# Hybrid attention and delta-net block: keys and own queries scaled by 1 / rms as they are read out of PSUM

### What is the reference?

```python
h = rms_norm(x, norm_mix_g)
a_q, a_k, a_v, d_qkv, d_z, d_beta, d_alpha = split(h @ w_in)
q, k = rms_norm(a_q, q_g), rms_norm(a_k, k_g)          # per head of 64
a_out = rms_norm(band_attention(q, k, a_v, rel_bias), att_g)
d_q, d_k, d_v = split(silu(causal_conv(d_qkv)))
o = gated_delta_rule(l2norm(d_q), l2norm(d_k), d_v, d_beta, d_alpha)   # triangular solve per chunk
x = x + concat([a_out, rms_norm(o) * silu(d_z)]) @ w_out
x = x + swiglu(rms_norm(x))
```

### Which lines change?

K is read out on VectorE as a product with RB, and so are the own queries; ScalarE's plain copies go. With that, EPS_ROWS and every product with it go. The sums of a K tile are taken at the third weight step (k == 2) inside the next K unit and no longer after the DQ unit between them. The first Gram product of the delta-net keys stands one weight step later. The five slots of the solve take 7, 6, 5, 5 and 8 of its 31 steps, where they took 8, 6, 5, 5 and 7.

```diff
-SOLVE_AT = {SOLVE_FROM: (0, 8), SOLVE_FROM + 2: (8, 14), SOLVE_FROM + 4: (14, 19), SOLVE_FROM + 6: (19, 24),
-            SOLVE_FROM + 7: (24, BLOCK - 1)}
+SOLVE_AT = {SOLVE_FROM: (0, 7), SOLVE_FROM + 2: (7, 13), SOLVE_FROM + 4: (13, 18), SOLVE_FROM + 6: (18, 23),
+            SOLVE_FROM + 7: (23, BLOCK - 1)}
...
-SIDE_AT.update({t: (t - 2, 1) for t in range(THIRD + 2, LAST["DV"] + 3)})
+SIDE_AT.update({t: (t - 2, 1 if t < LAST["DV"] + 3 else 2) for t in range(THIRD + 2, LAST["DQ"] + 2)})
...
 def unit_act(act, t):
...
-                elif kind != "V":
-                    act.wait_ge(unit_used, t + 1)
...
-                    if kind != "DQ":
-                        next_hi(act, t)
-                    if t == 0:
-                        queries_out(act)
+                    next_hi(act, t)
                     if t != FIRST["DV"]:
                         side_scale(act, behind(t))
                     if kind == "DQ":
-                        next_hi(act, t)
                         return
...
-                    act.activation(y, unit_ps(t), ACT.Copy).then_inc(evac_done, 1)
                     act.wait_ge(evac_done, plain_to(t))
...
 def unit_scale(dve, t):
...
+                if KINDS[t] == "K":
+                    dve.tensor_tensor(unit_out(t), unit_ps(t), RB[:, K_TILE * P:T], ALU.mult).then_inc(evac_done, 1)
+                    return
...
+            def queries_scaled(dve):
+
+                dve.wait_ge(unit_used, LAST["Q"] + 1)
+                dve.tensor_tensor(Q[:, :, :], heads(2), RB[:, T - P:T].unsqueeze(1).to_broadcast([P, NPAIR, P]), ALU.mult
+                                  ).then_inc(evac_done, NPAIR)
...
-                eps_rows(dve)
                 for t in range(NPROJ):
-                    if KINDS[t] in CONVS + ("V", "Z") and t != 1:
+                    if KINDS[t] in CONVS + ("K", "V", "Z") and t != 1:
                         unit_scale(dve, t)
...
                         unit_scale(dve, 1)
+                        queries_scaled(dve)
                         gates_scaled(dve)
...
-                if k == 3 + (t == PAIR_UNIT[0]):
+                if k == 3 + 2 * (t == PAIR_UNIT[0]):
                     for m in pair_at(t):
                         pre_gram(pe, m)
...
 def own_sums(pe, n):
...
-                    pe.matmul(ps[:, 3, :], ones_pair[:, :], QSQ[:, :], start=True, stop=False)
-                    mm = pe.matmul(ps[:, 3, :].rearrange("p (j c) -> p j c", c=P), ones_parts[0:2 * BLOCK, :],
-                                   EPS_ROWS[0:2 * BLOCK, T - P:T].unsqueeze(1).to_broadcast([2 * BLOCK, NPAIR, P]),
-                                   start=False, stop=True)
...
+                pe.matmul(ps[:, 3, :], (ones_pair if n == 1 else ones)[:, :], QSQ[:, :], start=True, stop=True).then_inc(N["mm"], 1)
...
 def side(pe, t):
...
-                        if not plain:
-                            mm = pe.matmul(ps_cols[:, first:last], ones_parts[0:2 * BLOCK, :],
-                                           EPS_ROWS[0:2 * BLOCK, T - w + first:T - w + last], start=False, stop=True)
+                        mm = pe.matmul(ps_cols[:, first:last], ones_pair[:, :], SIDE[:, first:last], start=True, stop=True)
...
                     project(pe, t)
...
-                    if t - 1 > LAST["DV"]:
+                    if t - 1 > LAST["DQ"]:
                         side(pe, t - 1)
```

More of the change, by code:

```diff
@@ L223, in hymba_block @@
         ident, ones, ones_pair, causal = (sb(n, [P, P]) for n in ("ident", "ones", "ones_pair", "causal"))
-        eps_col, eps_square_col = sb("eps_col", [P, 1]), sb("eps_square_col", [P, 1])
+        eps_col = sb("eps_col", [P, 1])
         att_ssq, att_rs = sb("att_ssq", [P, 1]), sb("att_rs", [P, 1])
@@ L244, in hymba_block @@
                                               [("STATE", [P, NHD, P], F32), ("VNEW", [P, NHD, P], F32)])
-        ((RAW_B,), (_, EPS_ROWS, RB)) = overlapped("region_raw", (RAW_BASE + RAW_SPARE) * D,
+        ((RAW_B,), (_, RB)) = overlapped("region_raw", (RAW_BASE + RAW_SPARE) * D,
                                                   [("RAW_B", [P, RAW_BASE + RAW_SPARE, D], F32)],
-                                                  [("pad_b", [P, RAW_BASE + RAW_SPARE - 2, D], F32), ("EPS_ROWS", [P, T], F32R),
-                                                   ("RB", [P, T], F32)])
+                                                  [("pad_b", [P, RAW_BASE + RAW_SPARE - 1, D], F32), ("RB", [P, T], F32)])
         SPLIT_B = sb("SPLIT_B", [P, SPLIT_BASE, 2, D], F32R)
@@ L596, in _ @@
                     if slot == RAW_BASE:
-                        sp.wait_ge(N["sum"], KT + 3)
+                        sp.wait_ge(N["sum"], KT + 1)
                         sp.wait_ge(J["normed"], sums_to(NPROJ))
@@ L622, in pool_consts @@
                 pool.memset(eps_col[:, :], EPS).then_inc(const_step, 1)
-                pool.memset(eps_square_col[:, :], EPS * EPS).then_inc(const_step, 1)
-                pool.wait_ge(const_step, 7)
+                pool.wait_ge(const_step, 6)
                 pool.affine_select(out=ident[:, :], in_=ident[:, :], compare_op=ALU.not_equal, fill=1.0, base=0,
@@ L632, in pool_consts @@
                                    pattern=[[-DHA, 2], [0, DHA]], channel_multiplier=1).then_inc(const_step, 1)
-                pool.wait_ge(const_step, 9)
+                pool.wait_ge(const_step, 8)
                 pool.affine_select(out=pair, in_=pair, compare_op=ALU.is_ge, fill=0.0, base=DHA - 1,
@@ L640, in pool_consts @@
                                    pattern=[[1, P]], channel_multiplier=-1).then_inc(const_step, 1)
-                pool.wait_ge(const_step, 12)
+                pool.wait_ge(const_step, 11)
                 pool.sem_inc(consts, 1)
@@ L782, in side_scale @@
                 act.wait_ge(J["mm"], sides_to(t))
[L783 to L787, removed]
+                act.activation(SIDE[:, cols], ps_cols[:, 0:w], ACT.Ln, bias=eps_col[:, :],
+                               scale=1.0 if KINDS[t] in CONVS else 1.0 / DHA).then_inc(J["free"], 1)
                 act.wait_ge(J["free"], sides_to(t))
@@ L793, in next_hi @@
                     hi_part(act, HI_AT[t])
-            def queries_out(act):
-                act.wait_ge(unit_used, LAST["Q"] + 1)
-                act.activation(flat(Q[:, :, :]), ps[:, 2, :], ACT.Copy).then_inc(evac_done, NPAIR)
             def own_square(act, t):
@@ L803, in own_square @@
                     parts_ready(act, THIRD + 1)
+                    act.wait_ge(evac_done, NPAIR)
                     act.activation(QSQ[:, :], flat(Q[:, :, :]), ACT.Square).then_inc(N["sq"], 1)
@@ L815, in own_rs @@
                 if n == 1:
-                    act.activation(QRS[:, :], ps[:, 3, :], ACT.Ln, bias=eps_square_col[:, :], scale=1.0 / DHA
+                    act.activation(QRS[:, :], ps[:, 3, :], ACT.Ln, bias=eps_col[:, :], scale=1.0 / DHA
                                    ).then_inc(N["rb"], 1)
                 else:
-                    act.wait_ge(N["sum"], KT + 2)
+                    act.wait_ge(N["sum"], KT)
                     act.activation(QRS[:, :], ps[:, 3, :], ACT.Ln, bias=eps_col[:, :]).then_inc(N["rb"], 1)
@@ L1059, in input_sum @@
                 dve.tensor_tensor(SQ_SUM[:, :], SQ_SUM[:, :], SQX[:, k % 2, :], ALU.add).then_inc(N["sum"], 1)
[L1061 to L1072, removed]
             def unit_scale(dve, t):
@@ L1497, in gram_queries @@
             def gram_queries(pe):
-                pe.wait_ge(N["sum"], KT + 3)
+                pe.wait_ge(N["sum"], KT + 1)
                 pe.wait_ge(S["kd"], NHD * OWN)
@@ L1580, in own_sums @@
                     pe.wait_ge(S["nl"], NT)
-                    pe.matmul(ps[:, 3, :], ones_pair[:, :], QSQ[:, :], start=True, stop=False)
-                    mm = pe.matmul(ps[:, 3, :].rearrange("p (j c) -> p j c", c=P), ones_parts[0:2 * BLOCK, :],
-                                   EPS_ROWS[0:2 * BLOCK, T - P:T].unsqueeze(1).to_broadcast([2 * BLOCK, NPAIR, P]),
-                                   start=False, stop=True)
-                else:
-                    mm = pe.matmul(ps[:, 3, :], ones[:, :], QSQ[:, :], start=True, stop=True)
-                mm.then_inc(N["mm"], 1)
+                pe.matmul(ps[:, 3, :], (ones_pair if n == 1 else ones)[:, :], QSQ[:, :], start=True, stop=True).then_inc(N["mm"], 1)
             def side(pe, t):
@@ L1603, in side @@
                 elif KINDS[t] in SUMS:
-                    plain = KINDS[t] in CONVS
                     for first in range(0, w, HALF):
                         last = min(first + HALF, w)
-                        mm = pe.matmul(ps_cols[:, first:last], (ones if plain else ones_pair)[:, :],
-                                       SIDE[:, side_cols(t).start + first:side_cols(t).start + last],
-                                       start=True, stop=plain)
-                        if not plain:
-                            mm = pe.matmul(ps_cols[:, first:last], ones_parts[0:2 * BLOCK, :],
```

(6 more changed lines are left out.)

### What does the profiler show before the change?

How to read it: one execution, slowest core, us unless ns; L and a number is a source line. 1 busy time by engine, 2 the same in 40 slices (tenths; PEclk the granted TensorE clock), 3 DMA queues, 4 the chain that set the end, 5 groups by cost and what they waited for, 6 DMA issues and landing times.

```text
span 401.5 us, 6477 instructions; the slowest of 8 cores (396.0 to 401.5 us)
## 1 busy us (share of the span) xinstructions
PE 379.2 (94%) x2497; PEld 322.6 (80%) x2497; DVE 282.4 (70%) x423; ACT 245.0 (61%) x348; POOL 115.6 (29%) x99
## 2 busy tenths in 40 slices
PE   0599999999999999999999989998999999999996
PEld 0487878787888988988999888887676888888894
DVE  2593775588678366887831366776489999989881
ACT  4694486697977763438131435434696988687750
POOL 2020142347877843322340184402330000000000
PEclk9789999999999999999999999999999999999999
DMA  7970520291313204224173897303898999999901
GB/s 173 327 238 2 162 101 2 69 293 60 96 45 103 61 16 157 107 104 158 52 180 83 224 370 280 106 4 105 240 357 299 304 336 339 346 316 318 373 20 52
DMA packets 34958, 70.06 MB, mean 174 GB/s; under 512 B 16560, under 2 KB 16752, under 8 KB 34928
## 3 DMA queue, kind: packets, MB, share of 16 engines
q1 hardware_dynamic: 34784, 69.64, 53.7%
q10 hardware_dynamic: 144, 0.00, 0.0%
HBM read 67.51 MB, written 2.13 MB: 173 GB/s over the span
## 4 chain that ended last, share of the span: by engine, by line
PE 83%; DVE 7%; ACT 4%; DMA 3%; issue 1%; POOL 0%; SPq 0%; DVEq 0%; ACTq 0%
PE ps L1521 30%; PE ps L501 24%; PE ps L1536 6%; DMA XT<-x_cols 3%; PE ps L1739 2%; PE ps L1751 2%; PE ps L1486 2%; PE ps L1615 1%; PE ps L1607 1%; PE ps L1698 1%; DVE DD L1174 1%; PE ps L1660 1%; PE ps L1728 1%; DVE SX L1247 1%; PE ps L1629 1%
## 5 line engine op out<-in xcount | busy, mean ns | idle before, releaser
L1521 PE MATMUL ps<-HT,SPLIT_B 128*128 128x512 f32 (+2 forms) x768 | 155.5, 360 | 13.4 <-DVE HT L1051 13.4
L1521 PEld LDWEIGHTS ps<-HT,SPLIT_B 128*128 128x128 f32 x768 | 131.2, 192 | 31.5 <-issue 11.3
L491 POOL TENSOR_TENSOR SPLIT_B<-RAW_B,SPLIT_B 128x1024 fp32r<-128x1024 f32 x16 | 38.5, 2407 | 86.4 <-ACT SPLIT_B L486 86.4
L501 PE MATMUL ps<-SPLIT_X,H2T 128*128 128x512 f32 (+1 forms) x204 | 45.6, 378 | 0.0
L501 PEld LDWEIGHTS ps<-SPLIT_X,H2T 128*128 128x128 f32 x204 | 36.5, 188 | 7.3 <-issue 0.3
L486 ACT ACTIVATE SPLIT_B<-RAW_B 128x1024 fp32r<-128x1024 f32 (+1 forms) x24 | 25.2, 1049 | 13.4 <-DMA RAW_B<-units 11.0
L491 DVE TENSOR_TENSOR SPLIT_X<-RAW_Y,SPLIT_X 128x1024 fp32r<-128x1024 f32 x24 | 28.2, 1218 | 0.2 <-ACT SPLIT_X L486 0.2
L486 ACT ACTIVATE SPLIT_X<-RAW_Y 128x1024 fp32r<-128x1024 f32 x24 | 24.1, 1054 | 1.2 <-PE ps L501 0.9
L1536 PE MATMUL ps<-HO,RAW_B 128*128 128x128 f32 (+1 forms) x192 | 24.2, 278 | 0.0
L501 PE MATMUL ps<-SPLIT_X,HIDT 128*128 128x512 f32 x96 | 24.0, 395 | 0.0
L918 ACT ACTIVATE PT<-ps 128x512 f32<-128x512 f32 (+1 forms) x16 | 6.1, 434 | 28.4 <-PE ps L1698 28.4
(11 more groups left out here) (243 smaller groups left out, 706.2 us busy)
## 6 DMA issues: line engine op xcount, KB each, us to landing
RAW_B<-units SPq DMA_DIRECT2D x53, 512.0 KB, 9.2
RAW_Y<-units SPq DMA_DIRECT2D x32, 512.0 KB, 12.5
RAW_X<-units SPq DMA_DIRECT2D x16, 512.0 KB, 10.5
XT<-x_cols SPq DMA_DIRECT2D x8, 512.0 KB, 13.9
BIAS<-bias_rows SPq DMA_DIRECT2D x8, 320.0 KB, 8.1
GRX<-gate_table SPq DMA_DIRECT2D x6, 256.0 KB, 5.7
BR<-gate_table SPq DMA_DIRECT2D x4, 256.0 KB, 4.6
BRX<-gate_table SPq DMA_DIRECT2D x4, 256.0 KB, 6.1
```

The costliest lines, as they stand in the source:

```text
L491: eng.tensor_tensor(split(j, 1)[:, cols], raw(j)[:, cols], split(j, 0)[:, cols].bitcast(F32), ALU.subtract).then_inc(lo_pool if lo_on_pool ...
L501: mm = pe.matmul(o, left(part), right(other)[:, n * o.shape[-1]:(n + 1) * o.shape[-1]], start=(first and part == 0 and other == 0), stop=( ...
L1521: mm = pe.matmul(ps[:, bank, col:col + (m1 - m0) * P].rearrange("p (m c) -> p m c", c=P), split(t, part)[:, tokens(k)], HT[:, m0:m1, other ...
```

### How fast was the old version?

| What | us |
| --- | --- |
| median of 3 runs (lowest, highest) | 403.12 (402.74, 450.37) |
| the profiled execution's own time | 403.26 |
| its span on the slowest core, core 1 | 401.5 |
| spans of the 8 cores | 396.0 to 401.5 |
| TensorE (PE) busy | 379.2 (94%) |
| VectorE (DVE) busy | 282.4 (70%) |
| ScalarE (ACT) busy | 245.0 (61%) |
| GpSimd (POOL) busy | 115.6 (29%) |
| TensorE waits at line 1486 for the delta-net keys | 0.7 |
| TensorE busy from 112 to 208 us, in windows | 96.0 of 96.0 |
| ACT, one key tile: Ln (line 786), Exp (line 789) | 0.79, 0.74 |
| DVE, one key tile times its scale (line 1142) | 0.89 |
| TensorE, sums of one key tile (line 1607) | 0.86 to 0.95 and 0.42, of which the eps rows (line 1611) stand apart |

### What did the forecast say?

TensorE bounds the stretch; 3.1 us of products and a 0.7 us wait saved make 3.8 us faster alone. With VectorE's read-out loop, 1.9 + 1.5 lost and 0.1 gained: 3.3 us slower, 406.0 us, between 400.5 and 410.0.

### What happened to the run time?

Change in run time: +1.8%.

The changed kernel takes 410.88 us (median of 5 runs, lowest 409.08), against 403.12 us before: a ratio of 1.0177, 95% interval 1.0146 to 1.0208. That is slower, as forecast, but by 1.8% where 0.7% was forecast, and above the stated range. The profiled execution took 409.08 us, its slowest core, core 2, 407.3 us. The experiments ran on two chips on which in every run, those of the kernel before too (422.14 and 429.16 us), the cores had mean granted clocks of only 0.81 to 0.97, so each is set against the kernel before on its own chip and judged by the stretch of the trace that the change touches, on cores 0 to 3, which have a clock of 1.00 from 100 us up to it.

A forecast was written before the change was run, and what follows sets the result against it.

The forecast's parts named there:

- the products saved: On TensorE, eps products for four key tiles and once for the queries would go, 3.1 us in all.
- a loop: Weight steps, sums, Ln and Exp, key scaling, solve steps and read-out set the pace: 13.1 us per turn, third turn 12.6.
- one held solve step: In each turn's solve on VectorE, one step lasts 2.05 us longer, as the step at 165.96 does.
- its term for the sums of a key tile: In the turn from one key unit to the next, the sums take 0.86 us.
- TensorE's granted clock could fall: In TensorE waits of 3 to 4 us the clock could fall, adding some us; no chance of its own.
- the loss, 3.3 us: Over the key units, 1.9 + 1.5 us lost and 0.1 gained, so 3.3 us slower.
- the forecast's own counter-case: Held steps fall where VectorE waits anyway; waits shrink to 2.0, 1.1 and 0.6 us, time 400.4 us; no chance of its own.
- 0.2 earlier: Third key unit: VectorE frees its banks at 162.0, no earlier than the old start, 162.18.
- 0.67 us of eps products: On TensorE, the eps products of each key tile go, 0.42 + 0.25 us.
- 0.7 had been forecast: TensorE's 0.7 us wait for the delta-net keys at line 1486 would be hidden by the later Gram product.

### Why was the prediction wrong?

**The main cause is that the read-out of the key tiles moved to VectorE, where it stands behind steps of the triangular solve that TensorE's next unit never had to wait for before.** The measured time is 410.88 us against 403.12. TensorE waits three times for the read-out, 9.5 us in all on the slowest core (9.5 to 11.3 over the cores), and behind the first wait its products, at half the clock, take 2.65 us longer. With the solve steps moved behind the read-out and nothing else, the stretch of the key and query tiles, 39.6 us before and 46.3 after, takes 37.8 us. With 3, 2 and 2 steps left ahead of the three read-outs, in place of 7, 6 and 5, the whole kernel takes 429.90 us against 429.16 for the one before on the same chip.

**Right: the mechanism and the direction.** The forecast said that TensorE would wait for the banks of a key tile while VectorE finishes its solve steps, and that this outweighs the products saved. It expected a loop, from one key unit to the next, of 13.1 and 12.6 us, with one held solve step in each. In the changed kernel with ScalarE's old order put back, where one step is held in each slot, these two turns took 13.47 and 12.96 us on a core whose clock stayed at 1.00 in them. The 0.4 us over the forecast fits its term for the sums of a key tile, 0.86 us: it left out their second part of 0.42 us, and the two take 1.24 us in the changed kernel.

**Wrong, first: the clock was named but left out of the sum.** The forecast ended with a remark that TensorE's granted clock could fall in waits of 3 to 4 us, which would add some us, and its sum had nothing for it. It did fall: in the changed kernel, after a wait of 7.02 us, the window from 163 to 168 us has a clock of 0.50, and a key and query tile that take 10.23 us from first to last product at full clock (177.50 to 187.73) take 12.88 (163.50 to 176.38). That is 2.65 us which the sum did not have. The Trainium skill, in "TensorE: Matmul & The Clock Gate", Part 1, says that the array's clock is gated by how busy TensorE has been of late; the trace agrees, with 0.50 behind the 7.02 us wait and 1.00 behind that of 1.11.

**Wrong, second: work that only moved was counted as gone.** The sums of the last key tile left the stretch of the key and query tiles for the first V unit. The forecast read the start of that unit as the loss, 3.3 us, but the way from there to the first merge product grew from 32.15 to 33.22 us, 1.07 us more. With the forecast 3.3 us, 2.65 of clock and 1.07 of moved sums, 7.0 us are explained; from the sums of the input's squares to the first merge product the slowest core took 179.93 us before and 186.68 after, 6.75 more, and the median rose by 7.8.

**Wrong, third: how the waits divide.** The forecast had waits of 3 to 4 us, each with one held solve step. They are 7.02, 1.11 and 1.41. The first is long because ScalarE now copies the weights of the unit three ahead before it takes Ln and Exp of the key tile, and those weights land only at 152.9 us, 4.4 us after the tile's sums are done. This swap is in the diff, and the forecast passed over it. The second and third are short because no solve step is held any more, which is the forecast's own counter-case (it had waits of 2.0, 1.1 and 0.6 us there): what holds a step is GpSimd's subtraction of the weights' low part, which follows ScalarE's copy, and the copy now comes early enough that VectorE is idle or scaling a key tile then. The two nearly cancel: with the swap undone the waits are 3.22, 3.25 and 2.67 us, 9.1 in all. The swap alone in the kernel before left the time at 422.16 us against 422.14. So it decides where the waits fall and hardly how long they are together. That the 3.3 us of the forecast fit the rest of the loss is therefore luck in part: counted from the sums of the input's squares, the third key unit begins 2.3 us later than before, where the forecast had it 0.2 earlier, and the two turns behind it take 11.35 (without the 2.65 of the clock) and 11.63 us, where the forecast had 13.1 and 12.6.

**The gain was there.** With the solve one unit later and ScalarE's old order, a turn from one key unit to the next without a wait took 9.95 us, against 11.14 before; the forecast had taken only 0.67 us of eps products off it. From the sums of the input's squares to the first query-tile product the changed kernel took 1.0 us less, where 0.7 had been forecast. With the solve's slots cut in two and ScalarE's old order, 426.92 us were measured against 429.16, a gain of 0.5% that is not clear of the noise, as the single times of the two overlap. What stands in the way there, by the trace, is the end of the solve, for which the first merge waits 2.8 us.

### What carries over to other kernels?

When a read-out moves to another engine, look at what stands ahead of it in that engine's program: TensorE now waits for all of it, and for whatever that in turn waits for. Price a new wait of several microseconds on TensorE with the slow products that may follow it, 2.65 us here, not with the wait alone. And a start time further down is a measure only if the same work lies ahead of it in both kernels.

### What did the runs show of the hardware?

A VectorE instruction with two tiles of SBUF as inputs is held while GpSimd's subtraction of 128 x 1024 elements in SBUF runs. In the kernel before, solve steps that take 0.25 to 0.42 us lasted 2.35, 2.45 and 2.50 us from 156.75, 165.96 and 176.85 us, and the subtractions ran from 156.61, 165.75 and 176.59 us for 2.38, 2.43 and 2.48; with ScalarE's old order in the changed kernel the two again began and ended within 0.3 us of each other, three times on every core. Two neighbours were not held: solve steps in the changed kernel took their 0.19 to 0.22 us beside GpSimd's fill of a tile (from 156.42 us, 2.67 us), and with that order and the solve one unit later a read-out of a key tile from PSUM took its usual 0.82 us (from 161.08) beside a subtraction (from 159.69, 2.38 us). The Trainium skill, in "SBUF — State Buffer", section "SBUF: two separate sides", says that VectorE and GpSimd share a port pair that one of them holds for a whole instruction, and that VectorE needs it when it has two SBUF inputs, only against a GpSimd instruction that reads SBUF. The trace agrees in all three cases.

The clock fell after waits shorter than the 7.02 us too, but not after each of them. With ScalarE's old order in the changed kernel, 12 products took 3.38, 3.57 and 3.25 us on one core behind waits of 3.22, 3.25 and 2.67 us, and 2.02, 2.03 and 2.03 us on another behind waits of 2.80, 3.26 and 2.73 us.
